# Scaling and shifting normalised token rows on GpSimd instead of the vector engine, in a mixture-of-experts trunk

**Profile.** The page is one execution under the profiler, slowest core; times in us unless marked ns, Lnnn a source line. Parts: engine busy times, 40 slices in busy tenths (PEclk is TensorE's granted clock), DMA queues, the critical chain, the costliest instruction groups (busy, mean ns, idle before and its releaser), DMA issues.

```text
span 1470.2 us, 29344 instructions
## 1 busy us (share of the span) xinstructions
PE 1426.2 (97%) x11325; PEld 1275.4 (87%) x11326; DVE 1172.7 (80%) x1580; ACT 950.9 (65%) x1257; POOL 76.5 (5%) x152
## 2 busy tenths in 40 slices
PE   7999989999999999999999999999999999999997
PEld 7988978999999899888788888888888888888884
DVE  5686578555535789867998998899989899898997
ACT  4464455433333796476677887778777887877873
POOL 8400000000000000000000000000000000000000
PEclk9999999999999999999999999999999999999999
DMA  8531004544445362217999999999999999999992
GB/s 262 157 100 35 2 17 145 171 144 148 157 133 165 91 182 88 87 59 284 324 391 396 402 391 398 349 396 384 369 398 346 410 379 363 398 350 410 392 344 93
DMA packets 162214, 371.62 MB, mean 253 GB/s; under 512 B 10232, under 2 KB 85968, under 8 KB 162128
## 3 DMA queue, kind: packets, MB, share of 16 engines
q1 hardware_dynamic: 159352, 361.18, 67.1%
q0 software_dynamic: 2160, 7.87, 2.0%
q10 hardware_dynamic: 616, 1.37, 0.2%
HBM read 360.68 MB, written 9.71 MB: 252 GB/s over the span
## 4 chain that ended last, share of the span: by engine, by line
PE 87%; DVE 7%; ACT 3%; issue 1%; DMA 1%; SPq 0%; DVEq 0%; ACTq 0%
PE psum L1367 11%; PE psum L1368 11%; PE psum L1369 11%; PE psum L595 10%; PE psum L596 9%; PE psum L597 9%; PE psum L1391 5%; PE psum L1393 5%; PE psum L1392 5%; PE psum L711 2%; PE psum L1376 1%; PE psum L1129 1%; DVE wd_lo L1464 1%; PE psum L695 1%; DVE w_lo L2180 1%
## 5 line engine op out<-in xcount | busy, mean ns | idle before, releaser
L2180 DVE TENSOR_TENSOR w_lo<-moe_ring,w_hi 128x1024 fp32r<-128x1024 f32 (+1 forms) x560 | 608.4, 1155 | 30.3 <-ACT w_hi L2912 30.3
L2912 ACT ACTIVATE w_hi<-moe_ring 128x1024 fp32r<-128x1024 f32 (+1 forms) x560 | 532.1, 1014 | 72.0 <-PE psum L1393 39.0
L1367 PE MATMUL psum<-w_hi,xe_hi 128*128 128x512 f32 (+1 forms) x768 | 288.8, 376 | 3.1 <-DVE xe_lo L2361 1.8
L1368 PE MATMUL psum<-w_hi,xe_lo 128*128 128x512 f32 (+1 forms) x768 | 286.4, 373 | 0.0
L1369 PE MATMUL psum<-w_lo,xe_hi 128*128 128x512 f32 (+1 forms) x768 | 286.0, 372 | 0.0
L1464 DVE TENSOR_TENSOR wd_lo<-arena,wd_hi 128x1024 fp32r<-128x1024 f32 x141 | 169.9, 1209 | 132.9 <-ACT wd_hi L2437 132.5
L595 PE MATMUL psum<-in_hi,wd_hi 128*128 128x320 f32 x800 | 250.5, 313 | 1.8 <-DVE wd_lo L1464 1.2
L2437 ACT ACTIVATE wd_hi<-arena 128x1024 fp32r<-128x1024 f32 (+1 forms) x140 | 146.1, 1047 | 157.0 <-PE psum L597 151.9
L597 PE MATMUL psum<-in_hi,wd_lo 128*128 128x320 f32 x800 | 247.2, 309 | 0.0
L596 PE MATMUL psum<-in_lo,wd_hi 128*128 128x320 f32 x800 | 247.2, 309 | 0.0
L1367 PEld LDWEIGHTS psum<-w_hi,xe_hi 128*128 128x128 f32 x768 | 144.9, 189 | 30.0 <-DVE w_lo L2180 2.5
(11 more groups left out here) (449 smaller groups left out, 1791.0 us busy)
## 6 DMA issues: line engine op xcount, KB each, us to landing
moe_ring<-in_moe_w SPq DMA_DIRECT2D x216, 1024.0 KB, 8.8
moe_ring<-in_moe_w SPq DMA_DIRECT2D x64, 768.0 KB, 5.2
arena<-in_ffn_w SPq DMA_DIRECT2D x30, 1024.0 KB, 5.3
arena<-in_w_in_c SPq DMA_DIRECT2D x16, 1024.0 KB, 5.5
arena<-in_w_in_ab SPq DMA_DIRECT2D x12, 1024.0 KB, 5.3
arena<-in_w_out_ab SPq DMA_DIRECT2D x4, 1024.0 KB, 5.1
arena<-in_w_out_c SPq DMA_DIRECT2D x4, 1024.0 KB, 5.0
arena<-in_ffn_w SPq DMA_DIRECT2D x4, 768.0 KB, 4.4
```

What stands on the lines that cost most here:

```text
L1367: pe.matmul(b[:, 0:w], xe_hi[:, k, :], hi_[:, c0:c1], start=(k == 0), stop=False)
L1368: pe.matmul(b[:, 0:w], xe_lo[:, k, :], hi_[:, c0:c1], start=False, stop=False)
L2180: dve.tensor_tensor(w_lo[:, i % UNITS, 0:unit_words(i)], moe_unit(i), w_hi[:, i % UNITS, 0:unit_words(i)], ALU.subtract)\
L2912: act.activation(w_hi[:, i % UNITS, 0:unit_words(i)], moe_unit(i), ACT.Copy).then_inc(S("e_hi"), 1)
```

**Old kernel.**

- measured time, median of 3 runs: 1468.71 us (1468.45 to 1468.92)
- profiled execution, its own time / span: 1471.95 us / 1470.2 us
- busy share of the span PE, DVE, ACT, POOL: 97%, 80%, 65%, 5%
- mean granted TensorE clock: 0.997
- 690 to 760 us (most of the first expert): PE, DVE, ACT, POOL busy: 66.72, 68.19, 52.34, 1.89 of 70 us
- 850 to 950 us (second expert on): PE, DVE, ACT, POOL busy: 100.00, 90.90, 78.17, 6.41 of 100 us
- six row operations on DVE: 1.21 to 1.22 us each, begun between 702.8 and 721.3 us

**Task.**

```python
def layer_norm(x, g, b):
    xc = x - mean(x)
    return xc * rsqrt(var + NORM_EPS) * g + b

x = layer_norm(ALPHA * x + out, p['ln_c_g'][j], p['ln_c_b'][j])
moe = moe_swiglu(x, router, w1, w3, w2)      # each expert: (silu(x w1) * (x w3)) w2, D=1024, D_FF=2816
x = layer_norm(ALPHA * x + moe, p['ln_moe_g'][j], p['ln_moe_b'][j])
```

**Change tried.** The function that did the two operations for one tile on the vector engine is removed, with its six places in the first expert. GpSimd does the same six operations in one go, just before its own expert loop, once the gain and bias have landed, all rows have been written and TensorE has read them for the first expert. The tiles' completion is signalled through the same semaphores as before, so the stores to `x_rows` and `y_rows` wait for the same counts.

```diff
-ROW_UNITS, STORE_UNITS, BASE_PIECE, LN_PIECE = [8, 10, 12, 14, 16, 18], [14, 18, 22], 22, 33
+STORE_UNITS, BASE_PIECE, LN_PIECE = [14, 18, 22], 22, 33
 # vector engine
-            def rows_scaled(i, a):
-
-                n = TILES[i][1]
-                if a == 0:
-                    dve.wait_ge(*at_count("ln_gb_in", 32))
-                    dve.tensor_tensor(xtok[0:n, i, :], xtok[0:n, i, :], ln_gb[0:n, 0, :], ALU.mult).then_inc(S("x_scaled"), 1)
-                else:
-                    dve.wait_ge(*at_count("x_scaled", i + 1))
-                    dve.tensor_tensor(xtok[0:n, i, :], xtok[0:n, i, :], ln_gb[0:n, 1, :], ALU.add).then_inc(S("x_whole"), 1)
...
-                        if i in ROW_UNITS:
-                            rows_scaled(*divmod(ROW_UNITS.index(i), 2))
 # GpSimd
             pool.tensor_tensor(gate_word[:, :], ones[0:1, 0:1], ones[0:1, 0:1], ALU.mult).then_inc(S("e_gate"), 2)
+            pool.wait_ge(*at_count("ln_gb_in", 32))
+            pool.wait_ge(*at_count("xtok_done", 6))
+            pool.wait_ge(S("e_features_full"), 2)
+            for i, (_, n) in enumerate(TILES):
+                pool.tensor_tensor(xtok[0:n, i, :], xtok[0:n, i, :], ln_gb[0:n, 0, :], ALU.mult).then_inc(S("x_scaled"), 1)
+                pool.wait_ge(*at_count("x_scaled", i + 1))
+                pool.tensor_tensor(xtok[0:n, i, :], xtok[0:n, i, :], ln_gb[0:n, 1, :], ALU.add).then_inc(S("x_whole"), 1)
             expert_loops(pool, expert_block, lambda n: None)
```

**Effect.** About level: a run takes 0.47% more time than it did.

The changed kernel takes 1477.49 us (median of 6 runs, 1475.22 to 1479.26), the kernel before 1469.72 us (6 runs, 1468.45 to 1472.63). The ratio is 1.0047, 95% interval 1.0037 to 1.0058: slower by 6.9 us, between 5.4 and 8.5. (The two medians alone are 7.8 us apart; the text goes by the ratio.)

A forecast was written before the change was run, and what follows sets the result against it. TensorE, in step with the vector engine in the first expert and busy afterwards, bounds the kernel. Up to 14.4 us shut out against 6.85 relieved is 7.5 later; gaps hide 1 to 2.5, leaving about +5.3: 1474.0 us, range 1467.0 to 1478.0.

The forecast's parts named there:

- What could be won: First expert: only TensorE's 1.2 us wait for low weight parts; about 1467.4 us if GpSimd worked beside the vector engine free.
- The price of one GpSimd operation: First expert, 1,024 columns: an estimated 2.4 us, from the 320 and 10 column rows; six times 14.4 us.
- The exclusion in both directions: First expert: GpSimd waits during two-operand vector operations; the vector engine was assumed to wait likewise, up to 14.4 us.
- relief: First expert: six row operations leave the vector engine, 6.85 us; three, 3.4 us, on the chain to TensorE's start at 726.00.
- being shut out: At the first low weight parts: GpSimd's six operations keep the vector engine out for up to 14.4 us, 7.5 us later net.
- gaps: First expert: stretches where the vector engine would wait anyway, said to hide 1 to 2.5 us of its delay.
- no slack at 726 us: At TensorE's late start at 726.00: TensorE already waited there, so it keeps the rest of the delay, about +5.3 us.

The follow-up runs named there:

- the removal alone: The changed kernel with its six GpSimd operations cut to 8 of 1,024 columns each: 1468.31 us against 1470.52 before the change, ratio 0.9987.

**Why the prediction was right.**

The forecast was slower by about 5.3 us, 1474.0 us with a range of 1467.0 to 1478.0; measured were 6.9 us (5.4 to 8.5) and 1477.49 us, half a microsecond inside the upper end. The direction and the cause were forecast; that the size came so close is in part luck (see "The sum"). The main cause: a GpSimd operation on two tensors in SBUF keeps the vector engine's operations on two tensors out for its whole length, and in the first expert TensorE waits for just what these write. With GpSimd's six operations in the changed places but only 8 columns wide, the kernel took 0.9987 of the time before (0.9977 to 0.9996); at full width it takes 1.0047. The length of GpSimd's operations alone is worth 1.0047 / 0.9987, about 8.8 us.

- **What could be won.** The prediction said 1.2 us, the time that TensorE stood waiting for low weight parts, though the row operations that left the vector engine had taken 6.85 us (six of about 1.14). With the removal alone this wait went to zero and the time fell by 1.9 us (0.6 to 3.4). That was right: TensorE has no idle time later, so work taken off another engine pays only about as far as TensorE waited for it.
- **The price of one GpSimd operation.** It was estimated at 2.4 us for 1,024 columns, from operations of 320 and 10 columns; the first, which met little on its way, took 2.41 us. That is twice the 1.14 us of the vector engine for the same shape.
- **The exclusion in both directions.** The trace of before showed only GpSimd waiting for the vector engine; that the vector engine waits too was assumed. It does: a 128x16 operation of 0.17 us lasted 2.31 us and ended with GpSimd's. When GpSimd started a little later and met nothing but subtracts, the two took turns, one of each in about 3.3 us, and 15 subtracts took 30.28 us in place of 17.2.
- **What it excludes over.** With GpSimd busy for as long with fills, which read nothing, the subtracts kept 1.15 us and the kernel took 0.9984 of the time before (0.9974 to 0.9993). So it isn't that GpSimd works. The Trainium skill, "SBUF — State Buffer", section "Who interferes with whom", says that a vector instruction with two SBUF inputs contends with a GpSimd instruction that reads SBUF and not with one that only writes; these runs agree on both counts.
- **The sum.** The prediction set the 6.85 us of relief against up to 14.4 us of being shut out, let gaps hide 1 to 2.5 us, and left the rest, about 5.3 us, to TensorE, since it had no slack at 726 us. The shutting out came as forecast: from the first half of the low features to the third subtract of a weight unit after them the vector engine took 19.57 us with the change (695.50 to 715.07) and about 7.5 before (694.25 to 701.8), 12.0 us more. But the relief could not count there, because before the change the first row operation begins only at 702.8. What stood against the 12.0 us was slack that the prediction put at nothing: before, this unit's low part lay ready for 4.5 us before TensorE took it. So TensorE came to the unit 18.86 us after its first product with an expert weight in place of 11.29, 7.6 us late. The relief then gave 1.9 us back: the unit that TensorE had reached late at 726.00, 31.01 us after that first product, it now reached after 36.67, 5.7 us late, chiefly because it no longer waits between 720 and 726 us. At the end 5.1 us are left between the two profiles. 12.0 less 6.85, the prediction's way, gives nearly the same, but that is a coincidence.
- **Where it was wrong.** The prediction placed the loss at 726 us, in the low weight parts. It fell before 715.11; GpSimd's last operation was over at 713.97, and at the unit of 726 the vector engine was 1.9 us ahead of TensorE. About half of the loss fell on something that the prediction didn't name: the second half of the low features, behind a row of small operations, was begun at 704.41 in place of 697.35, and TensorE waited 3.17 us for it. GpSimd started at 696.69, earlier than the vector engine had done this work. But this place was not the cause: with GpSimd held back until those features were written, the kernel took 1.0046 of the time before (1.0030 to 1.0063), and TensorE waited 8.0 us for low weight parts instead.
- **Why no more came back.** From 720 us to 1450 us TensorE is busy to within 0.1 us after the change, where it was idle for 1.5 us before; what else it lost at the start of the stage has nowhere to be made up.

**What to carry to other kernels.**

A light load on GpSimd (5% here) is no free capacity for a vector engine that runs two-operand operations: operations moved there can cost the vector engine GpSimd's longer time, 12.0 us for six here in place of 6.85, instead of nothing. Before moving work off an engine, read how long the bounding engine waits for it in that stage; that wait, 1.2 us of 6.85 here, is about the most that can be won. Then read how much slack there is at the place where the moved work will run, which need not be the place that it left. In a profile such an exclusion shows as operations of very different shape that end together, with the waiting counted as busy.

**What the runs showed of the hardware.**

- Operations with one operand were held too: under GpSimd's reads a 128x16 scalar operation lasted 2.31 us and a cast 1.75, under its fills 0.92 and 0.62, in place of 0.17 to 0.18 each. A reduction of 128x256 took 0.42 us in all of them. The Trainium skill, "SBUF — State Buffer", section "Who interferes with whom", counts scalar operations and casts among those that can take the shared ports and a reduction among those that can't on this chip; these runs agree.
- The two engines alternate rather than one starving the other: against a vector engine with a subtract always ready, GpSimd's operations took 3.23 to 3.36 us each in place of 2.41, one subtract to one of them (six subtracts in 20.07 us).
- GpSimd's 64-row operations took no less than the 128-row ones (3.36 and 3.24 us beside 3.23 to 3.36 where all met subtracts).
